# Layer-1 adaLN modulation steps spread through the layer-0 FFN-in loop of a two-layer hybrid diffusion trunk

## The chip, the cores and the metric

One Trainium2 chip, one program on its 8 cores, without communication between them. Cores 0 to 3 each compute four prompt sequences of 256 tokens, cores 4 to 7 one sample of 1024 tokens each, so that every core has 1024 tokens of width 1024 and reads all weights itself. The metric is the time on the device of the slowest core, in microseconds. Before the change it is 1286.27 us, the median of two runs (1285.43 and 1287.11).

## What is computed

```python
for l in range(DEPTH):                       # DEPTH = 2, D_MODEL = 1024, D_FF = 2816
    mod = (jax.nn.silu(c) @ w_ada[l] + b_ada[l])          # 6 * 1024 columns
    xl, _ = _layer(xl, mod, ...)
y = _rms_norm(xl, g_final)

def _layer(x, mod, ...):
    sh1, sc1, ga1, sh2, sc2, ga2 = jnp.split(mod, 6, axis=-1)
    h = _rms_norm(x, g_norm1) * (1.0 + sc1) + sh1
    proj = h @ w_in                                       # four token mixers read its columns
    x = x + ga1 * (jnp.concatenate([ya, yb, yc, yd], axis=-1) @ w_out)
    h = _rms_norm(x, g_norm2) * (1.0 + sc2) + sh2
    gt, up = jnp.split(h @ w_ffn_in, 2, axis=-1)
    x = x + ga2 * ((jax.nn.silu(gt) * up) @ w_ffn_out)
    return x, s_new
```

The change bears on two of these products that run side by side: `h @ w_ffn_in` of layer 0 and `silu(c) @ w_ada[1]`, the modulation vector of layer 1.

## The kernel before

Activations lie transposed, with the 1024 features on 8 x 128 partitions and the tokens in two halves of 512. `x` stays in SBUF as f32 (`xT`), the normed input as bf16 (`hT`). All weights are f32 in HBM and are cast to bf16 by the transfers that load them, which GpSimd's queue (POOL) issues.

**The weight ring.** Weights pass through `wring`, 4 slots of 1 MB in bf16 (128 partitions x 4096). `build_weight_queue` (L371 to L387) lists all chunks in one order; chunk i lies in slot i mod 4. `w_get` gives the next chunk, `w_done` retires one and issues the chunk four places later. `w_issue` writes a key `wslotN`, so POOL waits until every reader of the slot's old chunk is through, and POOL takes its instructions strictly in order:

```python
            slot = i % NSLOT
            dst = dst_fn(wring[:, slot, :])
            for (sel, src) in parts:
                P.dma('pool', sel(dst), src, writes=['wslot%d' % slot])
```

A chunk `('ada', 1, cc)` is one transfer (512 columns of `w_ada[1]`, 1024 KB as bf16). A chunk `('ffi', l, jj)` has two parts of 512 KB, gate and up columns. Both write the same key, so POOL holds the second part back until the first has landed. A chunk `('ffo', l, ct, hf)` is one transfer of 704 KB.

**FFN-in.** `ffn(l)` (L1122) runs 11 turns `jj`. A turn takes one `ffi` chunk: for two column groups and two token halves, 8 matmuls for the gate (`fm_group`, L606 or L612), a SiLU on ScalarE (L1135), 8 matmuls for the up part, and a product on VectorE (L1139) into the bf16 array `act`. That is 64 matmuls of 512 columns in a turn. The four large PSUM banks go round.

**Modulation of layer 1.** After each turn of layer 0, `mod_a_dve(1, jj)` runs on VectorE one `tensor_scalar` (L521) and seven `scalar_tensor_tensor` (L526) of 128x512 over the `ada` chunk; the last of them writes `macc`. One turn later `mod_b(1, jj - 1)` sums `macc` over the partitions with four matmuls of one column (L538), and `mod_fin` adds the bias on VectorE (L557). After turn 10 both `ada` chunks 10 and 11 are worked off and both of their `mod_b` follow, ahead of FFN-out.

**FFN-out.** 16 chunks `ffo`, each 22 matmuls (L1160) and one gated residual on VectorE (L1163). Then follow the norm of layer 1 (`norm_mod`; squares on ScalarE, sums on TensorE at L457) and its mixers.

The order of the ring in FFN-in of layer 0 is `ffi 0, ada 0, ffi 1, ada 1, ..., ffi 10, ada 10, ada 11, ffo ...`. The engines meet only through semaphores; each runs its own list in the order in which the program text emits it.

Of the kernel before, what the change touches and what calls it, by code (L numbers as in the profile page):

```python
# [9 lines left out]
ALU = mybir.AluOpType  # L10
# [213 lines left out]
def build_program(debug=None, stop_after=None, stop_sub=None):  # L224
# [19 lines left out]
    with contextlib.ExitStack() as st:  # L244
        P = Prog(nc, st)
# [19 lines left out]
        silu_f = T("silu_f", [128, 8], F32)  # L265
        onecol = T("onecol", [128, 2], BF16)
        macc = T("macc", [128, 2, 512], BF16)
# [62 lines left out]
        def build_weight_queue():  # L330
            defs = {}
            for l in range(DEPTH):
                wa = d_wada[l].rearrange("(kt p) c -> p kt c", p=128)
                for cc in range(12):
                    defs[('ada', l, cc)] = (lambda s: s.rearrange("p (kt c) -> p kt c", kt=8),
                                            [(lambda v: v, wa[:, :, cc * 512:(cc + 1) * 512])])
                wi = d_win[l]
                for ti in range(2):
                    parts = []
                    for s4 in range(4):  # L340
                        c0 = 1280 + s4 * 256 + ti * 128
                        parts.append((lambda v, s4=s4: v[:, :, s4, :], wi[:, c0:c0 + 128].rearrange("(kt p) c -> p kt c", p=128)))
                    defs[('rqk', l, ti)] = (lambda s: s.rearrange("p (kt s c) -> p kt s c", kt=8, s=4), parts)
                    parts = []
                    for s2 in range(2):
                        c0 = 2304 + s2 * 256 + ti * 128
                        parts.append((lambda v, s2=s2: v[:, :, s2, :], wi[:, c0:c0 + 128].rearrange("(kt p) c -> p kt c", p=128)))
                    defs[('rvg', l, ti)] = (lambda s: s[:, 0:2048].rearrange("p (kt s c) -> p kt s c", kt=8, s=2), parts)
                defs[('conv', l)] = (lambda s: s.rearrange("p (kt c) -> p kt c", kt=8),
                                     [(lambda v: v, wi[:, 0:512].rearrange("(kt p) c -> p kt c", p=128))])  # L350
                defs[('gmlp', l)] = (lambda s: s.rearrange("p (kt c) -> p kt c", kt=8),
                                     [(lambda v: v, wi[:, 512:1024].rearrange("(kt p) c -> p kt c", p=128))])
                defs[('pool', l)] = (lambda s: s[:, 0:2048].rearrange("p (kt c) -> p kt c", kt=8),
                                     [(lambda v: v, wi[:, 1024:1280].rearrange("(kt p) c -> p kt c", p=128))])
                wo = d_wout[l].rearrange("(kt p) c -> p kt c", p=128)
                for hh in range(2):
                    defs[('wo', l, hh)] = (lambda s: s.rearrange("p (kt c) -> p kt c", kt=8),
                                           [(lambda v: v, wo[:, :, hh * 512:(hh + 1) * 512])])
                wf = d_wfi[l].rearrange("(kt p) f -> p kt f", p=128)
                for jj in range(11):  # L360
                    parts = []
                    for two in range(2):
                        c0 = two * 2816 + jj * 256
                        parts.append((lambda v, two=two: v[:, :, two, :], wf[:, :, c0:c0 + 256]))
                    defs[('ffi', l, jj)] = (lambda s: s.rearrange("p (kt two c) -> p kt two c", kt=8, two=2), parts)
                wfo = d_wfo[l].rearrange("(j p) c -> p j c", p=128)
                for ct in range(8):
                    for hf in range(2):
                        defs[('ffo', l, ct, hf)] = (lambda s: s[:, 0:2816].rearrange("p (j c) -> p j c", j=22),
                                                    [(lambda v: v, wfo[:, :, ct * 128:(ct + 1) * 128])])  # L370
            order = []  # L371
            order += [('ada', 0, cc) for cc in range(4)]
            order += [('rqk', 0, 0), ('rvg', 0, 0)] + [('ada', 0, cc) for cc in range(4, 8)]
            order += [('rqk', 0, 1), ('rvg', 0, 1)] + [('ada', 0, cc) for cc in range(8, 12)]
            order += [('pool', 0), ('conv', 0), ('gmlp', 0)]
            order += [('wo', 0, 0), ('wo', 0, 1)]
            for jj in range(11):
                order.append(('ffi', 0, jj))
                order.append(('ada', 1, jj))
            order.append(('ada', 1, 11))  # L380
            order += [('ffo', 0, ct, hf) for hf in range(2) for ct in range(8)]
            order += [('rqk', 1, 0), ('rvg', 1, 0), ('rqk', 1, 1), ('rvg', 1, 1), ('pool', 1), ('conv', 1), ('gmlp', 1),
                      ('wo', 1, 0), ('wo', 1, 1)]
            order += [('ffi', 1, jj) for jj in range(11)] + [('ffo', 1, ct, hf) for hf in range(2) for ct in range(8)]
            assert len(order) == len(defs)
            for cid in order:
                wq_add(cid, defs[cid][0], defs[cid][1])  # L387
# [15 lines left out]
        def w_get(cid, ahead=0):  # L403
            i = wnext['i'] + ahead
            assert wchunks[i][0] == cid, (wchunks[i][0], cid)
            while wstate['issued'] <= i:
                w_issue()
            slot, dst = wkeys[cid]
            return dst, 'wslot%d' % slot

        def w_done():
            wnext['i'] += 1
            w_issue()
            while wstate['issued'] < min(len(wchunks), wnext['i'] + NSLOT):
                w_issue()
# [101 lines left out]
        def mod_a_dve(l, cc):  # L517
            wv, wk = w_get(('ada', l, cc))
            r = 2 + cc % 2
            acc = ntmp[:, r, :]  # L520
            P.op('dve', lambda e: e.tensor_scalar(out=acc, in0=wv[:, 0, :], scalar1=silu_f[:, 0:1], scalar2=None, op0=ALU.mult),  # L521
                 reads=[wk, 'silu_f'], writes=['ntmp%d' % r])
            for kt in range(1, 8):
                last = (kt == 7)
                dst = macc[:, cc % 2, :] if last else acc
                P.op('dve', lambda e, kt=kt, dst=dst: e.scalar_tensor_tensor(  # L526
                    out=dst, in0=wv[:, kt, :], scalar=silu_f[:, kt:kt + 1], in1=acc, op0=ALU.mult, op1=ALU.add),
                    reads=[wk, 'silu_f', 'ntmp%d' % r], writes=['macc%d' % (cc % 2)] if last else ['ntmp%d' % r])
            w_done()

        def mod_b(l, cc):
            if l == 1:
# [589 lines left out]
        def ffn(l):  # L1122
# [1 line left out]
            act = A.alloc(BF16, [128, 22, 1024])  # L1124
            sgt = A.alloc(F32, [128, 2, 512])
            for jj in range(11):
                wv, wk = w_get(('ffi', l, jj))
                for j2 in range(2):
                    j = jj * 2 + j2
                    for half in range(2):  # L1130
                        hs = slice(half * 512, (half + 1) * 512)
                        psG, pkG = ps_big()
                        fm_group(lambda kt, j2=j2, wv=wv: wv[:, kt, 0, j2 * 128:(j2 + 1) * 128], half, psG, pkG, wk)
                        r = half
                        rop('act', lambda e, psG=psG, r=r: e.activation(out=sgt[:, r, :], in_=psG[:], func=AF.Silu),  # L1135
                            reads=[pkG], writes=['sgt%d' % r])
                        psU, pkU = ps_big()
                        fm_group(lambda kt, j2=j2, wv=wv: wv[:, kt, 1, j2 * 128:(j2 + 1) * 128], half, psU, pkU, wk)
                        rop('dve', lambda e, psU=psU, r=r, j=j, hs=hs: e.tensor_tensor(out=act[:, j, hs], in0=psU[:], in1=sgt[:, r, :],  # L1139
                                                                                     op=ALU.mult),  # L1140
                            reads=[pkU, 'sgt%d' % r], writes=['act%d_%d' % (j, half)])
                w_done()
                if l == 0:
                    mod_a(1, jj)
                    if jj >= 1:
                        mod_b(1, jj - 1)
                    if jj == 10:
                        mod_a(1, 11)
            if l == 0:
                mod_b(1, 10)  # L1150
                mod_b(1, 11)
            for half in range(2):
                hs = slice(half * 512, (half + 1) * 512)
                for ct in range(8):
# [3 lines left out]
                    def mm(e, pst=pst, wv=wv, hs=hs):  # L1158
# [5 lines left out]
                        out=xT[:, ct, hs], in0=pst[:], scalar=mod_l[l][:, 40 + ct:41 + ct], in1=xT[:, ct, hs], op0=ALU.mult, op1=ALU.add),  # L1164
                        reads=[pk, 'modp%d_5' % l, 'xh%d_%d' % (ct, half)], writes=['xh%d_%d' % (ct, half)])
                    w_done()

        stage = {'n': 0}

# [4 lines left out]
        try:  # L1174
# [28 lines left out]
            for half in range(2):  # L1203
                hs = slice(half * 512, (half + 1) * 512)
                for kt in range(8):
                    r = kt % 2
# [174 lines left out]
```

How the kernel before makes its waits and increments, by code:

```python
            def f(e):  # L119
                for item in self.streams[name]:
                    if item[0] == 'wait':
                        e.wait_ge(sems[item[1]], item[2])
                    elif item[0] == 'op':
                        ins = item[1](e)
                        ins.then_inc(sems[item[2]], 1)
                    else:
                        _, out, in_, s, kw = item
                        e.dma_start(out=out, in_=in_, **kw).then_inc(sems[s], 16)
```

## Time and profile before

| | us |
|---|---|
| median of two runs | 1286.27 |
| the profiled execution, its own time | 1287.54 |
| span of its slowest core (core 7) | 1285.7 |
| span of its fastest core (core 1) | 1265.9 |
| TensorE busy on core 7 | 954.5 (74%) |
| VectorE busy | 471.7 (37%) |
| ScalarE busy | 321.0 (25%) |
| GpSimd busy | 206.0 (16%) |

All times in the rows further down count from the first instruction of the core. A timeline row gives start, length, engine, line and operation of a run of like instructions; brackets at its end give how long the engine sat idle ahead of it and what released it. For a transfer, the row on POOL is its issue; the time to landing is listed apart. One hundred matmuls of 512 columns take about 22 us at the full TensorE clock and the double at half of it.

### The profile page before, as it was taken

How to read it: one execution, taken by the hardware profiler on the slowest of the kernel's cores; microseconds unless marked ns; L12 is line 12 of the kernel's file. 1: busy time of each engine (PE TensorE's matmuls, PEld its weight loads, DVE VectorE, ACT ScalarE, POOL GpSimd, SP SyncE). 2: the span in 40 equal slices, each digit the busy share in tenths (PEclk: the TensorE clock that was granted, in tenths of full speed). 3: DMA queues.
4: the chain of work that ended last, by engine and by line, in shares of the span. 5: the costliest groups of instructions: out<-in, count | busy, mean ns of one | idle time of the engine just before them, and what ended most of it. 6: DMA issues, size and time to landing. Idle time of an engine off the chain costs nothing.

```text
span 1285.7 us, 13611 instructions; the slowest of 8 cores (1265.9 to 1285.7 us)
## 1 busy us (share of the span) xinstructions
PE 954.5 (74%) x4528; PEld 426.9 (33%) x4528; DVE 471.7 (37%) x758; ACT 321.0 (25%) x534; POOL 206.0 (16%) x175
## 2 busy tenths in 40 slices
PE   0638668558487988985987474855838799999895
PEld 0304324223142433432433042422314244444342
DVE  0054442553134544556111546465413422111114
ACT  1264033211524311110001632421152431111003
POOL 1010201074000111111221100007400101111220
PEclk9568678689587989998999586868958799999998
DMA  9993756622024498899999741312202535656993
GB/s 238 122 134 53 79 95 98 92 33 33 1 33 66 56 122 111 122 133 131 117 127 92 100 59 44 49 27 33 33 1 33 66 40 75 82 58 66 121 147 133
DMA packets 207507, 104.71 MB, mean 81 GB/s; under 512 B 122576, under 2 KB 203472, under 8 KB 206800
## 3 DMA queue, kind: packets, MB, share of 16 engines
q0 software_dynamic: 196848, 87.76, 57.7%
q1 hardware_dynamic: 10592, 16.09, 3.9%
q8 instruction: 38, 0.62, 0.2%
q14 instruction: 29, 0.24, 0.1%
HBM read 186.35 MB, written 5.24 MB: 149 GB/s over the span
## 4 chain that ended last, share of the span: by engine, by line
PE 59%; DMA 15%; DVE 11%; ACT 7%; issue 6%; DVEq 1%; POOL 0%; ACTq 0%; POOLq 0%; SPq 0%
PE ps L612 27%; PE ps L1160 9%; DMA wring<-w_ffn_in 5%; PE ps L1112 5%; PE ps L992 5%; DMA wring<-w_ffn_out 4%; DMA wring<-w_ada 4%; PE ps L457 2%; DMA arena<-tabs 2%; PE ps L606 2%; PE ps L508 2%; ACT hT L480 1%; PE ps L688 1%; PE ps L1064 1%; DVE ntmp L526 1%
## 5 line engine op out<-in xcount | busy, mean ns | idle before, releaser
L612 PE MATMUL ps<-hT,wring 128*128 128x512 bf16 x1888 | 442.4, 396 | 25.0 <-DMA wring<-w_ffn_in 18.4
L612 PEld LDWEIGHTS ps<-hT,wring 128*128 128x128 bf16 x1888 | 190.9, 102 | 267.9 <-issue 66.7
L1160 PE MATMUL ps<-arena,wring 128*128 128x512 bf16 x704 | 160.8, 391 | 12.3 <-DMA wring<-w_ffn_out 12.1
L1139 DVE TENSOR_TENSOR arena<-ps,arena 128x512 bf16<-128x512 f32 x88 | 60.4, 691 | 201.2 <-PE ps L612 167.1
L1135 ACT ACTIVATE arena<-ps 128x512 f32<-128x512 f32 x88 | 52.3, 597 | 266.1 <-PE ps L612 255.6
L455 ACT ACTIVATE sqb<-xT_sb 128x512 bf16<-128x512 f32 x80 | 44.4, 617 | 240.5 <-PE ps L457 170.7
L1160 PEld LDWEIGHTS ps<-arena,wring 128*128 128x128 bf16 x704 | 70.0, 100 | 102.5 <-issue 25.9
L128 POOL DMA_DIRECT2D wring<-w_ffn_in x44 | 40.0, 909 | 394.8 <-DMA wring<-w_ffn_in 133.9
L1163 DVE SCALAR_TENSOR_TENSOR xT_sb<-ps,mod,xT_sb 128x512 f32<-128x512 f32 x32 | 24.0, 751 | 149.4 <-PE ps L1160 149.4
L992 PE MATMUL ps<-arena 128*128 128x512 bf16 x248 | 58.9, 402 | 20.8 <-DVE arena L984 20.8
L128 POOL DMA_DIRECT2D wring<-w_ffn_out x32 | 43.0, 1345 | 165.4 <-PE ps L1160 98.3
L128 POOL DMA_DIRECT2D wring<-w_in x30 | 26.2, 876 | 233.1 <-DMA wring<-w_in 81.5
L508 PE MATMUL ps<-wring,silu_c 128*1 128x512 bf16 x96 | 32.3, 502 | 37.3 <-DMA wring<-w_ada 37.3
L1112 PE MATMUL ps<-yTm,wring 128*128 128x512 bf16 x256 | 58.6, 393 | 1.2 <-ACT yTm L942 1.2
L526 DVE SCALAR_TENSOR_TENSOR ntmp<-wring,silu_f,ntmp 128x512 f32<-128x512 bf16 x72 | 54.1, 751 | 8.2 <-DVE ntmp L526 0.9
L477 DVE SCALAR_TENSOR_TENSOR ntmp<-xT_sb,modA,rs_n 128x512 f32<-128x512 f32 x64 | 43.2, 748 | 37.0 <-ACT rs_n L461 20.1
L649 PE MATMUL ps<-arena,spbf_sb 128*128 128x512 bf16 x32 | 13.4, 420 | 51.5 <-DVE arena L671 51.5
L457 PE MATMUL ps<-sqb,ones_bf 128*128 128x512 bf16 x80 | 34.5, 501 | 18.8 <-ACT sqb L455 16.9
L606 PE MATMUL ps<-hT,wring 128*128 128x512 bf16 x96 | 37.7, 503 | 13.8 <-ACT hT L480 8.7
L128 POOL DMA_DIRECT2D wring<-w_ada x24 | 21.4, 895 | 151.2 <-PE ps L650 74.3
L778 PE MATMUL ps<-arena 128*128 128x128 bf16 x32 | 8.0, 250 | 47.3 <-DVE arena L766 47.2
L992 PEld LDWEIGHTS ps<-arena 128*128 128x128 bf16 x248 | 24.9, 101 | 54.9 <-issue 28.6
(146 smaller groups left out, 902.6 us busy)
## 6 DMA issues: line engine op xcount, KB each, us to landing
wring<-w_ada POOLq DMA_DIRECT2D x24, 1024.0 KB, 12.9
wring<-w_ffn_in POOLq DMA_DIRECT2D x44, 512.0 KB, 6.0
wring<-w_ffn_out POOLq DMA_DIRECT2D x32, 704.0 KB, 13.1
wring<-w_in POOLq DMA_DIRECT2D x24, 256.0 KB, 4.9
xT_sb<-xT SPq DMA_DIRECT2D x8, 512.0 KB, 14.6
arena<-tabs SPq DMA_DIRECT2D x4, 1024.0 KB, 5.6
wring<-w_in POOLq DMA_DIRECT2D x4, 1024.0 KB, 13.3
wring<-w_out POOLq DMA_DIRECT2D x4, 1024.0 KB, 9.0
```

Of the source, the lines that this page charges most:

```text
L128: e.dma_start(out=out, in_=in_, **kw).then_inc(sems[s], 16)
L455: P.op('act', lambda e, kt=kt, r=r: e.activation(out=sqb[:, r, :], in_=xT[:, kt, hs], func=AF.Square), reads=['xh%d_%d' % (kt, half)], wri ...
L457: P.op('pe', lambda e, kt=kt, r=r: e.matmul(pst[:], lhsT=ones_bf[:], rhs=sqb[:, r, :], start=(kt == 0), stop=(kt == 7)), reads=['sqb%d' % ...
L508: ins = e.matmul(prow[0:1, :], lhsT=silu_c[:, kt:kt + 1], rhs=wv[:, kt, :], start=(kt == 0), stop=(kt == 7))
L526: P.op('dve', lambda e, kt=kt, dst=dst: e.scalar_tensor_tensor(out=dst, in0=wv[:, kt, :], scalar=silu_f[:, kt:kt + 1], in1=acc, op0=ALU.mu ...
L606: tok = P.op('pe', lambda e, kt=kt: e.matmul(pst[:], lhsT=wv_kt_fn(kt), rhs=hT[:, kt, hs], start=(kt == 0), stop=(kt == 7)), reads=[wk, 'h ...
L612: ins = e.matmul(pst[:], lhsT=wv_kt_fn(kt), rhs=hT[:, kt, hs], start=(kt == 0), stop=(kt == 7))
L992: rop('pe', lambda e, pst=pst, r=r, ti=ti, half=half, k=k, kk=kk: e.matmul(pst[:].rearrange("p (s x) -> p s x", s=2), lhsT=dg[:, r, kk, :] ...
L1112: ins = e.matmul(pst[:], lhsT=wv[:, kt, c4 * 128:(c4 + 1) * 128], rhs=yT[:, kt, hs], start=(kt == 0), stop=(kt == 7))
L1135: rop('act', lambda e, psG=psG, r=r: e.activation(out=sgt[:, r, :], in_=psG[:], func=AF.Silu), reads=[pkG], writes=['sgt%d' % r])
L1139: rop('dve', lambda e, psU=psU, r=r, j=j, hs=hs: e.tensor_tensor(out=act[:, j, hs], in0=psU[:], in1=sgt[:, r, :], op=ALU.mult), reads=[pkU ...
L1160: ins = e.matmul(pst[:], lhsT=wv[:, j, :], rhs=act[:, j, hs], start=(j == 0), stop=(j == 21))
```

## The change

In layer 0's FFN-in loop the eight VectorE steps on the `ada` chunk of a turn are no longer emitted behind the turn, but in pairs behind each of the turn's four products. For this the ring's order becomes `ada 0, ffi 0, ada 1, ffi 1, ...`: both chunks of a turn are held through the turn and retired at its end, the `ada` chunk first. After turn 10 only `ada` chunk 11 is worked off ahead of FFN-out, and its `mod_b` moves behind the fourth column tile of FFN-out.

```diff
             for jj in range(11):
+                order.append(('ada', 1, jj))
                 order.append(('ffi', 0, jj))
-                order.append(('ada', 1, jj))
             order.append(('ada', 1, 11))
...
+        def mod_steps(l, cc):
+            wv, wk = w_get(('ada', l, cc))
+            r = 2 + cc % 2
+            acc = ntmp[:, r, :]
+            steps = []
+            steps.append(lambda: P.op('dve', lambda e: e.tensor_scalar(out=acc, in0=wv[:, 0, :], scalar1=silu_f[:, 0:1], scalar2=None,
+                                                                     op0=ALU.mult), reads=[wk, 'silu_f'], writes=['ntmp%d' % r]))
+            for kt in range(1, 8):
+                last = (kt == 7)
+                dst = macc[:, cc % 2, :] if last else acc
+                steps.append(lambda kt=kt, dst=dst, last=last: P.op('dve', lambda e: e.scalar_tensor_tensor(
+                    out=dst, in0=wv[:, kt, :], scalar=silu_f[:, kt:kt + 1], in1=acc, op0=ALU.mult, op1=ALU.add),
+                    reads=[wk, 'silu_f', 'ntmp%d' % r], writes=['macc%d' % (cc % 2)] if last else ['ntmp%d' % r]))
+            return steps
...
             for jj in range(11):
-                wv, wk = w_get(('ffi', l, jj))
+                steps = []
+                if l == 0:
+                    steps = mod_steps(1, jj)
+                    wv, wk = w_get(('ffi', l, jj), ahead=1)
+                else:
+                    wv, wk = w_get(('ffi', l, jj))
...
+                        for _ in range(2):
+                            if steps:
+                                steps.pop(0)()
+                while steps:
+                    steps.pop(0)()
                 w_done()
                 if l == 0:
-                    mod_a(1, jj)
+                    w_done()
                     if jj >= 1:
                         mod_b(1, jj - 1)
-                    if jj == 10:
-                        mod_a(1, 11)
+            if l == 0:
+                for st_ in mod_steps(1, 11):
+                    st_()
+                w_done()
             if l == 0:
                 mod_b(1, 10)
-                mod_b(1, 11)
...
                     w_done()
+                    if l == 0 and half == 0 and ct == 3:
+                        mod_b(1, 11)
```

On VectorE, one turn of the loop before the change (L1139 is the product of gate and up, L521 and L526 are the eight modulation steps):

```order
168 L1139 TENSOR_TENSOR arena<-ps,arena 128x512 x4
169 L521 TENSOR_SCALAR ntmp<-wring,silu_f 128x512
170 L526 SCALAR_TENSOR_TENSOR ntmp<-wring,silu_f,ntmp 128x512 x6
171 L526 SCALAR_TENSOR_TENSOR macc<-wring,silu_f,ntmp 128x512
172 L1139 TENSOR_TENSOR arena<-ps,arena 128x512 x4
```

The same turn after it (L1159 is the product now, L536 and L541 the eight steps):

```order
168 L1159 TENSOR_TENSOR arena<-ps,arena 128x512
169 L536 TENSOR_SCALAR ntmp<-wring,silu_f 128x512
170 L541 SCALAR_TENSOR_TENSOR ntmp<-wring,silu_f,ntmp 128x512
171 L1159 TENSOR_TENSOR arena<-ps,arena 128x512
172 L541 SCALAR_TENSOR_TENSOR ntmp<-wring,silu_f,ntmp 128x512 x2
173 L1159 TENSOR_TENSOR arena<-ps,arena 128x512
174 L541 SCALAR_TENSOR_TENSOR ntmp<-wring,silu_f,ntmp 128x512 x2
175 L1159 TENSOR_TENSOR arena<-ps,arena 128x512
176 L541 SCALAR_TENSOR_TENSOR ntmp<-wring,silu_f,ntmp 128x512
177 L541 SCALAR_TENSOR_TENSOR macc<-wring,silu_f,ntmp 128x512
```

The steps stand two by two behind the products, and the last two still stand behind the turn's last product.

On POOL's queue, the loads of the last turns and the first of FFN-out before the change:

```order
50 L128 DMA wring<-w_ffn_in 128x8x256 x2
51 L128 DMA wring<-w_ada 128x8x512
52 L128 DMA wring<-w_ffn_in 128x8x256 x2
53 L128 DMA wring<-w_ada 128x8x512 x2
54 L128 DMA wring<-w_ffn_out 128x22x128 x16
```

The same place after it:

```order
50 L128 DMA wring<-w_ada 128x8x512
51 L128 DMA wring<-w_ffn_in 128x8x256 x2
52 L128 DMA wring<-w_ada 128x8x512
53 L128 DMA wring<-w_ffn_in 128x8x256 x2
54 L128 DMA wring<-w_ada 128x8x512
55 L128 DMA wring<-w_ffn_out 128x22x128 x16
```

In every turn the `ada` transfer now stands ahead of the two parts of `ffi`; the number of transfers is the same.

On TensorE, the end of FFN-in before the change (L538 sums `macc`, L1160 is FFN-out):

```order
183 L612 MATMUL ps<-hT,wring 128x512 x64
184 L538 MATMUL ps<-onecol,macc 128x1 x12
185 L1160 MATMUL ps<-arena,wring 128x512 x352
```

And after it (L627, L553 and L1186 are the same three):

```order
183 L627 MATMUL ps<-hT,wring 128x512 x64
184 L553 MATMUL ps<-onecol,macc 128x1 x8
185 L1186 MATMUL ps<-arena,wring 128x512 x88
186 L553 MATMUL ps<-onecol,macc 128x1 x4
187 L1186 MATMUL ps<-arena,wring 128x512 x264
```

The last four of the twelve small matmuls stand behind four chunks of FFN-out.

## Rows read from the trace of the kernel before

**Rows 1.** Cores: span and mean granted TensorE clock.

```profile
core 1: 1265.9 us, clock 0.854
core 7: 1285.7 us, clock 0.840
```

**Rows 2.** The chain that ended last, by line, on core 7.

```profile
PE ps L612 27%; PE ps L1160 9%; DMA wring<-w_ffn_in 5%; PE ps L1112 5%; PE ps L992 5%; DMA wring<-w_ffn_out 4%; DMA wring<-w_ada 4%; PE ps L457 2%; DMA arena<-tabs 2%; PE ps L606 2%; PE ps L508 2%; ACT hT L480 1%; PE ps L688 1%; PE ps L1064 1%; DVE ntmp L526 1%
```

**Rows 3.** TensorE's timeline on core 7, FFN-in and FFN-out of layer 0.

```profile
446.35 13.97 PE L612 MATMUL ps<-hT,wring 128*128 128x512 bf16 x64 [1.55 <-DMA wring<-w_ffn_in]
...
480.32 0.24 PE L538 MATMUL ps<-onecol,macc 128*128 128x1 bf16 x4
481.15 13.97 PE L612 MATMUL ps<-hT,wring 128*128 128x512 bf16 x64 [0.59 <-DMA wring<-w_ffn_in]
494.96 0.24 PE L538 MATMUL ps<-onecol,macc 128*128 128x1 bf16 x4
500.80 15.28 PE L612 MATMUL ps<-hT,wring 128*128 128x512 bf16 x64 [5.60 <-DMA wring<-w_ffn_in]
...
519.27 15.66 PE L612 MATMUL ps<-hT,wring 128*128 128x512 bf16 x64 [3.11 <-DMA wring<-w_ffn_in]
...
582.71 13.97 PE L612 MATMUL ps<-hT,wring 128*128 128x512 bf16 x64
596.52 0.24 PE L538 MATMUL ps<-onecol,macc 128*128 128x1 bf16 x4
604.08 0.25 PE L538 MATMUL ps<-onecol,macc 128*128 128x1 bf16 x4 [7.32 <-DVE mod L557]
611.21 0.24 PE L538 MATMUL ps<-onecol,macc 128*128 128x1 bf16 x4 [6.88 <-DVE mod L557]
611.54 30.89 PE L1160 MATMUL ps<-arena,wring 128*128 128x512 bf16 x132
...
700.38 1.03 PE L457 MATMUL ps<-sqb,ones_bf 128*128 128x512 bf16 x4
```

**Rows 4.** VectorE's timeline on core 7 behind turn 10.

```profile
596.86 0.69 DVE L1139 TENSOR_TENSOR arena<-ps,arena 128x512 bf16<-128x512 f32 x1 [2.76 <-PE ps L538]
597.47 0.48 DVE L521 TENSOR_SCALAR ntmp<-wring,silu_f 128x512 f32<-128x512 bf16 x1
598.05 5.03 DVE L526 SCALAR_TENSOR_TENSOR ntmp<-wring,silu_f,ntmp 128x512 f32<-128x512 bf16 x6
```

**Rows 5.** POOL's timeline on core 7: issues of the weight transfers.

```profile
431.62 1.02 POOL L128 DMA_DIRECT2D wring<-w_ffn_in  x1 [29.61 <-PE ps L612]
...
481.19 1.03 POOL L128 DMA_DIRECT2D wring<-w_ffn_in  x1 [6.21 <-PE ps L538]
490.23 0.87 POOL L128 DMA_DIRECT2D wring<-w_ffn_in  x1 [8.01 <-DMA wring<-w_ffn_in]
...
495.83 1.02 POOL L128 DMA_DIRECT2D wring<-w_ffn_in  x1 [3.86 <-PE ps L538]
509.00 0.87 POOL L128 DMA_DIRECT2D wring<-w_ffn_in  x1 [12.15 <-DMA wring<-w_ffn_in]
```

**Rows 6.** `ada` transfers of FFN-in, core 7: size, median time to landing.

```profile
wring<-w_ada POOLq DMA_DIRECT2D x10, 1024.0 KB, 12.4
```

**Rows 7.** The same on core 1.

```profile
wring<-w_ada POOLq DMA_DIRECT2D x10, 1024.0 KB, 11.4
```

**Rows 8.** One issue on core 7, at 545.4 us, and the range of all in FFN-in.

```profile
wring<-w_ada POOLq DMA_DIRECT2D x1, 1024.0 KB, 10.1
...
DMA to landing us min/median/max: 5.9/10.1/14.6
```

**Rows 9.** The four `ffo` transfers issued on core 7 between 590 and 613 us.

```profile
wring<-w_ffn_out POOLq DMA_DIRECT2D x4, 704.0 KB, 10.0
```

**Rows 10.** Core 7: turns 2-9, FFN-out: PE, PEld, DVE, ACT, POOL, PEclk, DMA, GB/s.

```profile
446.35:582.71 136.36, 119.55 (x544) 53.14 (x545) 66.28 (x103) 19.11 (x32) 21.25 (x24) 0.94 0.91 124
...
611.54:700.38 88.84, 82.29 (x353) 35.41 (x354) 11.43 (x16) 2.52 (x4) 20.06 (x16) 0.94 1.27 116
```

## The prediction

> **What bounds the kernel now.** I read the spans of the cores first. Core 7 is the slowest with 1285.7 us [rows 1]; its rows are used below, and the others run the same program. The chain that ended last, by line, says that TensorE's matmuls set most of the time, with the weight transfers next: 5% waiting for `w_ffn_in`, 4% for `w_ffn_out`, and 1% for the modulation steps on VectorE [rows 2]. The stretch that the change touches is FFN-in and FFN-out of layer 0. In TensorE's timeline the reader is to see two things [rows 3]. First, turn 2 starts at 446.35 and turn 10 at 582.71, so eight turns take 136.36 us, or 17.05 each, while one turn of 64 matmuls takes 13.97 us at full clock; the difference is waits for `w_ffn_in`, up to 5.60 us, and turns of 15.28 and 15.66 us behind the longer waits. The stretch's granted clock is 0.94 [rows 10], so parts of it ran at the lower of the two levels. Second, behind turn 10 TensorE waits 7.32 and 6.88 us for the modulation of chunks 10 and 11, and FFN-out begins only at 611.54. FFN-out itself takes 88.84 us [rows 10].
>
> **Why FFN-in waits.** POOL's issues show the loop [rows 3, 5]. A turn's last matmul ends near 480.3, its slot comes free, and part one of the `ffi` chunk two turns later is issued at 481.19. Part two follows at 490.23, when part one has landed, and TensorE starts on that chunk at 500.80. So from the end of turn a to the readiness of turn a+2 passes a chain c of 0.87 + 9.04 + 10.57 = 20.5 us; the next one is 0.87 + 13.17 + 10.27 = 24.3 us (494.96 to 519.27). Turn a+1 runs within it. Two turns take one chain and one turn of matmuls, which gives a period T = (c + PE) / 2. With a mean PE of 14.94 us (119.55 us in eight turns [rows 10]), 17.05 us says that c is now 19.2 us on average.
>
> **The change, part by part.**
>
> *Steps spread through the turn.* A step costs 0.84 us (5.03 for six), the first 0.48 [rows 4]. Two steps and a product are 2.4 us, and a product comes up every 13.97 / 4 = 3.5 us, so VectorE keeps pace. The steps behind the turn cost TensorE nothing in turns 0 to 9 either, since four PSUM banks cover the 6 us. Worth: 0.
>
> *The gap behind turn 10.* Today 611.54 - 596.76 = 14.8 us. After the change TensorE still waits once for chunk 10's last step: from the last matmul to the product 0.3 us, product 0.6, two steps 1.6 [rows 4], together 2.5 us. Chunk 11's eight steps (0.48 + 7 x 0.84 = 6.4 us) then run under the first two chunks of FFN-out. Gain at this place: 12.3 us.
>
> *What FFN-out gives back.* Today three of its chunks are issued in or ahead of the gap and have landed when it starts. After the change only chunk 0 has: chunks 1 and 2 are issued when turn 10's slots come free, 2.6 us behind its last matmul. Chunk 1 lands 10.0 us later [rows 9], at 12.6, TensorE has finished chunk 0 at 2.5 + 4.8 = 7.3 (132 matmuls in 30.89 us are 5.1 per chunk, 4.8 at full clock) and waits 5.5 us with its start-up. Of the 12.3 us, 6.8 are left. Bounds: 0 left, as the whole of FFN-out is near what the transfers give (88.84 us against 16 x 4.8 = 76.8 of matmuls), and 12.3, if chunk 1 lands in time.
>
> *The ring's new order.* Here the cost lies. At the end of a turn POOL now stands first at the `ada` transfer, which waits for the last VectorE step on the old `ada` chunk. So nothing is issued for 2.6 us behind the last matmul instead of 0.87 (0.3 + 0.6 + 1.6 + 0.1 for the hand-over). Then come `ada` and part one of `ffi` together, 1.5 MB; part two waits until part one has landed behind the `ada` transfer. Before, part one went first, over the rest of an older `ada` transfer, and the new `ada` ran beside TensorE's turn with nobody waiting for it. No row shows `ada` and part one issued together from an idle queue, but part two and `ada`, the same 1.5 MB issued 0.87 us apart, stand in each turn: 0.87 + 12.4 = 13.3 us on core 7, 0.87 + 11.4 = 12.3 on core 1, at least 0.87 + 10.1 = 11.0, at most 0.87 + 14.6 = 15.5 [rows 5 to 8]. I take 12.3, the lower median, since a longer period thins out the load of 124 GB/s [rows 10]. Hand-over to part two 0.5 us. Part two to TensorE's start: 10.57 and 10.27 in the rows, 5.9 at least [rows 8]; with an empty queue ahead of it I take 7.2. Sum: c = 2.6 + 12.3 + 0.5 + 7.2 = 22.6 us, bounds 2.6 + 11.0 + 0.6 + 5.9 = 20.1 and 2.6 + 15.5 + 0.5 + 10.5 = 29.1.
>
> Here a rule speaks against my sum. The Trainium skill, page "DMA: Bandwidth & Descriptors", section "Anatomy of one DMA — SWDGE (gpsimd) path", gives a transfer issued by GpSimd as 2.0 us plus its bytes at 436 GB/s. As an estimate by that rule, with the f32 bytes read, 3.15 MB take 9.2 us and part two 4.4, so c would be 16.7, T 15.8 and the kernel some 16 us faster than now. The trace disagrees: 12.4 us for one `ada` transfer, and never under 10.1 [rows 6, 8]. The page marks its table as taken with one core streaming, and here all eight load.
>
> **Sum.** *First turn that waits*: turn 0's last matmul ends at about 430.75 (0.87 ahead of POOL's 431.62 [rows 5]); turn 2 starts at 446.35, 15.6 later. With c = 22.6 it starts 7.0 us later. *Eight turns*: T = (22.6 + 14.9) / 2 = 18.75 instead of 17.05, 8 x 1.7 = 13.6. *End*: -6.8. In total 7.0 + 13.6 - 6.8 = +13.8 us on the profiled execution's 1287.54 us, which lies 1.3 above the median; on the median 1286.3 + 13.8 = **1300 us**. In general the sum is 5c - 99.2, so it turns at c = 19.8 us. A chain of 20.1, the lower bound, is already past it.
>
> What the layer does afterwards (norm, mixers, layer 1) keeps its instructions and its order; it starts later by the same amount. `mod_b` of chunk 11 inside FFN-out is 0.24 us.
>
> **Rivals.**
>
> 1. *The ring turns slower* (the forecast, c from 21 to 25): 1292 to 1312 us. For it: POOL's order and POOL's waits are in the program itself. Chance 0.58.
> 2. *The shared rate sets the period, not the order.* FFN-in moves 124 GB/s and FFN-out 116 on core 7 [rows 10], nearly alike though their transfers differ, which looks like a common limit. Then a longer wait at the head of the queue is made up by faster transfers, c stays near 20, T at 17.0 to 17.3: first turn +4.5, turns 0 to +2, end -6.8: 1284 to 1291 us, no change. Against it: single `ada` transfers differ from 10.1 to 14.6 us. Chance 0.22.
> 3. *Faster*: the gap's 12.3 us are kept whole because chunk 1 of FFN-out lands in time, with c at its lower bound of 20.1 and turns at 13.97 us (T = 17.0): 4.5 - 12.3 = -7.8, 1278 us. One thing decides: whether a pair of transfers issued into an empty queue lands within 11 us; from c = 19.8 down the kernel gains. The rule of the page named above would be its extreme. Chance 0.08, of which 0.02 for more than 2%.
> 4. *Much slower*: all cores now pause and load at the same moments, the transfers are at their upper end and every second turn runs partly at the low clock: c = 26, T = 20.8 with PE 15.66: 10.4 + 30 - 6.8 = +34, 1320 us. For it: behind waits of 3.11 and 5.60 us the turns took 15.66 and 15.28 us [rows 3]. Chance 0.12.
>
> **Range and chances.** 1284 to 1314 leaves out most of rivals 3 and 4, about 0.18; the forecast's own range is 1292 to 1312. A change of 2%, about what a measurement of this kernel can tell from none, means under 1260.5 or over 1312: faster 0.02, same 0.86, slower 0.12.
>
> **What would show each step.** In the profile after: TensorE idle for about 30 us between the starts of turns 2 and 10, where it is 136.36 - 119.55 = 16.8 us now [rows 10], in waits of L627 for `w_ffn_in`, with turn 2 starting 7 us later in relation to turn 0; POOL's `w_ada` issue 2.6 us behind a turn's last matmul and released by VectorE; its second `w_ffn_in` issue 12 to 13 us behind the `ada` issue. Behind turn 10 one wait of 2.2 us on VectorE in place of 14.2. In FFN-out a wait of about 5 us for `w_ffn_out` ahead of its second chunk. The forecast is wrong if the period of turns 2 to 10 stays at 17 us, or if part one of `ffi` does not land behind `ada` but before it.

## The result and the profile after

The changed kernel takes 1.0245 times as long as the kernel before, 95% interval [1.0211, 1.0279], from 11 and 10 runs: medians 1319.4 and 1287.1 us. That is slower by about 31 us, where the forecast was 14. The direction was right and the size was not.

In some executions, whatever the kernel, the cores of one die run at a lower clock; the ratios leave these out, and the profile of e1 below, where it was cores 0 to 3, is read from cores 4 to 7 alone.

Cores of the changed kernel, span and granted clock:

```profile
core 1: 1317.8 us, clock 0.846
core 7: 1317.2 us, clock 0.835
```

I stay on core 7, as before; its span grew by 31.5 us, and core 1, the fastest before [rows 1], now ends last by 0.6. TensorE's timeline on core 7, to be laid beside [rows 3]:

```profile
444.21 0.24 PE L553 MATMUL ps<-onecol,macc 128*128 128x1 bf16 x4
454.45 16.08 PE L627 MATMUL ps<-hT,wring 128*128 128x512 bf16 x64 [9.99 <-DMA wring<-w_ffn_in]
470.36 0.24 PE L553 MATMUL ps<-onecol,macc 128*128 128x1 bf16 x4
470.47 13.97 PE L627 MATMUL ps<-hT,wring 128*128 128x512 bf16 x64
...
497.37 16.79 PE L627 MATMUL ps<-hT,wring 128*128 128x512 bf16 x64 [12.85 <-DMA wring<-w_ffn_in]
514.00 0.24 PE L553 MATMUL ps<-onecol,macc 128*128 128x1 bf16 x4
514.10 13.97 PE L627 MATMUL ps<-hT,wring 128*128 128x512 bf16 x64
...
555.33 0.24 PE L553 MATMUL ps<-onecol,macc 128*128 128x1 bf16 x4
555.43 13.97 PE L627 MATMUL ps<-hT,wring 128*128 128x512 bf16 x64
569.25 0.24 PE L553 MATMUL ps<-onecol,macc 128*128 128x1 bf16 x4
577.70 15.89 PE L627 MATMUL ps<-hT,wring 128*128 128x512 bf16 x64 [8.21 <-DMA wring<-w_ffn_in]
...
616.55 15.25 PE L627 MATMUL ps<-hT,wring 128*128 128x512 bf16 x64 [8.97 <-DMA wring<-w_ffn_in]
631.64 0.24 PE L553 MATMUL ps<-onecol,macc 128*128 128x1 bf16 x4
634.33 0.24 PE L553 MATMUL ps<-onecol,macc 128*128 128x1 bf16 x4 [2.45 <-DVE mod L572]
634.56 4.91 PE L1186 MATMUL ps<-arena,wring 128*128 128x512 bf16 x22
648.74 7.15 PE L1186 MATMUL ps<-arena,wring 128*128 128x512 bf16 x22 [9.27 <-DMA wring<-w_ffn_out]
...
730.73 1.03 PE L457 MATMUL ps<-sqb,ones_bf 128*128 128x512 bf16 x4
```

Before the change, turn 1 on core 7 ended with these small matmuls, 1.8 us ahead of turn 2 (446.35 [rows 3]):

```profile
444.55 0.24 PE L538 MATMUL ps<-onecol,macc 128*128 128x1 bf16 x4
```

The turns come in pairs now. An even turn starts behind a wait of 8 to 13 us and runs partly at the lower clock (15.25 to 16.79 us instead of 13.97), the odd one follows at once. Turn 2 starts 10.2 us behind turn 1's end (1.8 before); from there to turn 10 pass 162.10 us (136.36 before). Behind turn 10 one wait of 2.45 us stands in place of the two of 14.2, and ahead of FFN-out's second chunk one of 9.27. From turn 10's end to the norm pass 99.1 us, 103.9 before [rows 3]. Together that is 8.4 us ahead of turn 2, 25.7 in the eight turns, 1.3 in turn 10 itself, and 4.8 given back behind it: 30.6 of the 31.5 us. The stretches of turns 2 to 9 and of FFN-out, columns as in [rows 10]:

```profile
454.45:616.55 162.10, 121.17 (x544) 53.43 (x545) 67.06 (x105) 19.14 (x32) 21.45 (x24) 0.87 0.76 104
634.56:730.73 96.17, 79.61 (x358) 34.56 (x357) 17.07 (x25) 2.52 (x4) 21.86 (x17) 0.95 1.32 119
```

TensorE's own work has hardly changed (121.17 us against 119.55); the turns carry 104 GB/s instead of 124. The page's groups, over both layers, say the same: the idle time ahead of FFN-in's matmuls rose from 25.0 to 59.7 us, ahead of FFN-out's from 12.3 to 24.6 (each page of the profile is that of its slowest core, 7 before and 1 after). Before:

```profile
L612 PE MATMUL ps<-hT,wring 128*128 128x512 bf16 x1888 | 442.4, 396 | 25.0 <-DMA wring<-w_ffn_in 18.4
...
L1160 PE MATMUL ps<-arena,wring 128*128 128x512 bf16 x704 | 160.8, 391 | 12.3 <-DMA wring<-w_ffn_out 12.1
```

After:

```profile
L627 PE MATMUL ps<-hT,wring 128*128 128x512 bf16 x1888 | 441.9, 396 | 59.7 <-DMA wring<-w_ffn_in 52.6
...
L1186 PE MATMUL ps<-arena,wring 128*128 128x512 bf16 x704 | 159.9, 389 | 24.6 <-DMA wring<-w_ffn_out 24.6
```

Where the waits come from stands in POOL's timeline on core 7 (compare [rows 5]):

```profile
473.62 0.87 POOL L128 DMA_DIRECT2D wring<-w_ada  x1 [9.28 <-DVE mod L572]
474.49 0.88 POOL L128 DMA_DIRECT2D wring<-w_ffn_in  x1
486.79 0.87 POOL L128 DMA_DIRECT2D wring<-w_ffn_in  x1 [11.42 <-DMA wring<-w_ffn_in]
487.66 0.88 POOL L128 DMA_DIRECT2D wring<-w_ada  x1
488.52 0.90 POOL L128 DMA_DIRECT2D wring<-w_ffn_in  x1
505.61 0.88 POOL L128 DMA_DIRECT2D wring<-w_ffn_in  x1 [16.20 <-DMA wring<-w_ffn_in]
...
558.59 0.87 POOL L128 DMA_DIRECT2D wring<-w_ada  x1 [10.24 <-DVE mod L572]
559.54 0.87 POOL L128 DMA_DIRECT2D wring<-w_ffn_in  x1
570.83 0.87 POOL L128 DMA_DIRECT2D wring<-w_ffn_in  x1 [10.42 <-DMA wring<-w_ffn_in]
572.50 0.87 POOL L128 DMA_DIRECT2D wring<-w_ada  x1 [0.80 <-DVE mod L572]
```

Turn 6 ends at 555.33. Its `ada` slot is refilled at 558.59, 3.3 us later, when VectorE is through; part two of the next `ffi` chunk goes out at 570.83, when part one has landed behind `ada`; TensorE starts turn 8 at 577.70. The chain is 3.3 + 12.2 + 6.9 = 22.4 us. For turn 4 it is 3.3 + 13.2 + 10.6 = 27.0 (470.36, 473.62, 486.79, 497.37). And for an odd turn `ada` and part one leave directly behind part two of the even one (487.66 behind 486.79), three transfers in a row, and the next part two waits until 505.61, 17.9 us. The two parts two, issued at 486.79 (even chunk) and at 505.61 (odd chunk), took this long to land:

```profile
wring<-w_ffn_in POOLq DMA_DIRECT2D x1, 512.0 KB, 10.4
...
wring<-w_ffn_in POOLq DMA_DIRECT2D x1, 512.0 KB, 5.9
```

The even chunk's landing at 497.2 released turn 4 at 497.37. The odd chunk had landed at 511.5, 2.6 us before turn 5 began at 514.10. TensorE waits for the even chunks only; the odd ones are ready just before their turn comes.

VectorE's end of turn 6, where the 3.3 us arise:

```profile
555.67 0.69 DVE L1159 TENSOR_TENSOR arena<-ps,arena 128x512 bf16<-128x512 f32 x1 [1.25 <-PE ps L553]
556.28 0.74 DVE L541 SCALAR_TENSOR_TENSOR ntmp<-wring,silu_f,ntmp 128x512 f32<-128x512 bf16 x1
557.13 0.75 DVE L541 SCALAR_TENSOR_TENSOR macc<-wring,silu_f,ntmp 128x512 bf16<-128x512 bf16 x1
```

The last step ends at 557.88, and POOL's transfer begins 0.7 us behind it.

### The profile page after: what moved, and what is told of

Same layout as the page of the kernel before. It is cut to its first block, busy times and chain, and to the rows that moved or that the text cites. A ratio compares the mean times of both kernels' runs of the same rounds, so it can differ in the third digit from the quotient of the medians.

```text
span 1317.8 us, 13611 instructions; the slowest of 8 cores (1298.0 to 1317.8 us)
## 1 busy us (share of the span) xinstructions
PE 949.0 (72%) x4528; PEld 423.5 (32%) x4528; DVE 471.6 (36%) x758; ACT 320.9 (24%) x534; POOL 204.4 (16%) x175
## 4 chain that ended last, share of the span: by engine, by line
PE 55%; DMA 19%; DVE 10%; ACT 7%; issue 7%; DVEq 1%; POOL 0%; ACTq 0%; POOLq 0%; SPq 0%
PE ps L627 26%; DMA wring<-w_ffn_in 7%; PE ps L1186 7%; DMA wring<-w_ffn_out 6%; PE ps L1127 4%; PE ps L1007 4%; DMA wring<-w_ada 3%; PE ps L457 2%; DMA arena<-tabs 2%; PE ps L621 2%; PE ps L508 2%; ACT hT L480 1%; PE ps L703 1%; PE ps L1079 1%; DVE arena L864 1%
## 5 line engine op out<-in xcount | busy, mean ns | idle before, releaser
L627 PE MATMUL ps<-hT,wring 128*128 128x512 bf16 x1888 | 441.9, 396 | 59.7 <-DMA wring<-w_ffn_in 52.6
L627 PEld LDWEIGHTS ps<-hT,wring 128*128 128x128 bf16 x1888 | 190.7, 102 | 302.1 <-issue 100.6
L1186 PE MATMUL ps<-arena,wring 128*128 128x512 bf16 x704 | 159.9, 389 | 24.6 <-DMA wring<-w_ffn_out 24.6
L1159 DVE TENSOR_TENSOR arena<-ps,arena 128x512 bf16<-128x512 f32 x88 | 60.8, 691 | 236.6 <-PE ps L627 217.7
L1186 PEld LDWEIGHTS ps<-arena,wring 128*128 128x128 bf16 x704 | 69.6, 100 | 113.9 <-issue 37.4
L541 DVE SCALAR_TENSOR_TENSOR ntmp<-wring,silu_f,ntmp 128x512 f32<-128x512 bf16 x72 | 53.8, 747 | 4.1
## 6 DMA issues: line engine op xcount, KB each, us to landing
wring<-w_ffn_out POOLq DMA_DIRECT2D x32, 704.0 KB, 14.9
wring<-w_in POOLq DMA_DIRECT2D x4, 1024.0 KB, 12.8
```

The lines of the kernel that those rows point to most:

```text
L541: steps.append(lambda kt=kt, dst=dst, last=last: P.op('dve', lambda e: e.scalar_tensor_tensor(out=dst, in0=wv[:, kt, :], scalar=silu_f[:, ...
L627: ins = e.matmul(pst[:], lhsT=wv_kt_fn(kt), rhs=hT[:, kt, hs], start=(kt == 0), stop=(kt == 7))
L1186: ins = e.matmul(pst[:], lhsT=wv[:, j, :], rhs=act[:, j, hs], start=(j == 0), stop=(j == 21))
```

## The experiments

My theory was *queue order*: POOL's strict order, with `ada` ahead of `ffi` and its slot given back late, lengthens the chain c, the time from a turn's end until the chunk of the turn two later is ready. Rivals: *spread steps* (the steps between the products, or holding both chunks to the turn's end, cost the time) and *shared rate* (together the cores load what they can, whatever the order). Each run below gives the ratio to the kernel before, run on the same chip in the same session. The last three columns are worked out from TensorE's timelines: wait ahead of turn 2, period of turns 2 to 10, and time from turn 10's end to the norm, in us, mean over the eight cores (over cores 4 to 7 for e1).

| kernel | ratio [95%] | wait | period | end |
|---|---|---|---|---|
| before | 1 | 1.1 | 16.73 | 101.2 |
| changed | 1.0245 [1.0211, 1.0279] | 10.2 | 19.66 | 98.2 |
| e1 old ring order | 0.9975 [0.992, 1.003] | 0.9 | 16.67 | 96.7 |
| e2 new ring order alone | 1.0503 [1.0408, 1.0598] | 15.1 | 22.12 | 102.2 |
| e3 early steps | 1.0108 [0.9989, 1.0228] | 8.0 | 17.33 | 93.3 |
| e4 the same | 1.0098 [1.0058, 1.0137] | 8.2 | 17.05 | 94.1 |
| e5 changed, parts together | 1.0023 [0.9968, 1.0078] | 6.1 | 17.07 | 98.7 |
| e6 before, parts together | 0.9858 [0.9731, 0.9986] | 0.1 | 13.95 | 103.9 |
| e7 changed end alone | 1.0007 [0.9954, 1.0061] | 0.9 | 16.60 | 98.2 |
| e8 thin `ada` | 1.0033 [1.0000, 1.0066] | 4.7 | 16.86 | 95.9 |
| e9 filled waits | 1.0218 [1.0147, 1.0289] | 10.6 | 19.43 | 95.5 |
| e10 e1 and parts together | 0.9813 [0.9703, 0.9923] | 0.1 | 13.95 | 98.7 |
| e11 as e10 | 0.9804 [0.9759, 0.9848] | 0.1 | 13.93 | 99.6 |
| e12 as e6 | 0.9809 [0.9762, 0.9855] | 0.1 | 13.91 | 103.6 |

**e1, the ring's old order under the spread steps.**

```diff
+                order.append(('ffi', 0, jj))
                 order.append(('ada', 1, jj))
-                order.append(('ffi', 0, jj))
...
-                    steps = mod_steps(1, jj)
-                    wv, wk = w_get(('ffi', l, jj), ahead=1)
+                    wv, wk = w_get(('ffi', l, jj))
+                    steps = mod_steps(1, jj, ahead=1)
```

> The changed kernel with the ring's old order (ffi ahead of ada in every turn); the steps on VectorE stay spread through the turn, and the end of FFN-in stays as changed. Theory 'queue order': the chain from a turn's end to the readiness of the turn two later goes back to about 19 us and the period of turns 2 to 10 from 19.7 to about 17 us; with the shorter gap behind turn 10 kept, 1280 to 1287 us. Rival 'spread steps' (the steps between the products, or the later retirement of both chunks, cost the time): the period stays at 19 us or more and the time over 1310 us.

The period went back to 16.7 us and the time to that of before, within an interval of about 0.6% to either side. The spread steps cost nothing that this can tell, and the theory of the spread steps falls.

**e2, the new order without the spread steps.**

```diff
-                wv, wk = w_get(('ffi', l, jj))
+                wv, wk = w_get(('ffi', l, jj), ahead=(1 if l == 0 else 0))
...
-                w_done()
                 if l == 0:
                     mod_a(1, jj)
+                w_done()
+                if l == 0:
```

> The kernel before with the ring's new order alone: ada ahead of ffi, both retired behind the eight steps, which stay behind the turn's last product. Theory 'queue order': the ada transfer now waits 0.3 + 0.6 + 6.4 + 0.8 = 8.1 us behind a turn's last matmul where the changed kernel waits 3.3, so the chain grows from 24.4 to about 29 us, the period to about 22 us, and the time to about 1340 us (1330 to 1350). Rival 'spread steps': without spread steps the time stays at about 1286 us.

+5.0%, or about 1352 us, at the top of what was expected; the period of 22.1 us is the expected one. On core 0 turn 2 ends and POOL issues `ada` 8.5 us later:

```profile
470.21 0.24 PE L538 MATMUL ps<-onecol,macc 128*128 128x1 bf16 x4
```

```profile
478.71 0.87 POOL L128 DMA_DIRECT2D wring<-w_ada  x1 [13.49 <-DVE arena L1139]
```

So the order does the harm, and the spread steps do part of the repair, by giving the slot back after 3.3 us instead of 8.5.

**e3 and e4, nothing but a product behind the last matmul.**

```diff
-                        for _ in range(2):
+                        for _ in range(4):
                             if steps:
                                 steps.pop(0)()
```

> The changed kernel with the eight steps behind the first two of a turn's four products (four each), so that nothing but a product stands on VectorE behind the last matmul; both chunks are still retired at the turn's end. Theory 'queue order', by its first term: POOL's ada issue moves from 3.3 to about 0.9 us behind the last matmul, the chain shortens by 2.4 us, the period by 1.2 us, the time by about 12 us, to 1306 us. Rival 'shared rate' (the loads of all cores set the period): what is issued earlier lands no earlier, no change, 1315 to 1322 us.

> The changed kernel with the eight steps behind the first two of a turn's four products (four each), and the ada chunk retired as soon as they are through, so that POOL issues the ada transfer of the turn two later in the middle of a turn and part one of ffi at its end. Theory 'queue order': nobody waits for ada at a turn's end any more, part one goes 0.9 us behind the last matmul, the chain is 18 to 20 us as before the change, the period 16.5 to 17 us; with the shorter gap, 1275 to 1287 us. Rival 'shared rate with pairs of turns' (any holding back of loads to turn ends costs): 1295 us or more.

The premise of e4 was mistaken: where `w_done` stands in the program text doesn't matter as long as POOL's order and its waits stay, and the traces of e3 and e4 show the same instructions on every engine. In e3 already POOL issues `ada` ahead of the turn's end; on core 1 turn 2 ends at 463.27:

```profile
461.79 0.87 POOL L128 DMA_DIRECT2D wring<-w_ada  x1 [5.38 <-DVE arena L1159]
464.15 0.87 POOL L128 DMA_DIRECT2D wring<-w_ffn_in  x1 [1.48 <-PE ps L553]
```

So the two are one kernel measured twice, +1.0%. The period fell by 2.3 to 2.6 us where 1.2 were expected: not only was the late slot gone, but `ada` had a lead on part one. The wait ahead of turn 2 fell only from 10 to 8 us. The late slot and the lead together are worth about 1.4 of the 2.45%; what the late slot is worth alone isn't separated.

**e5 and e6, both parts of an `ffi` chunk issued together**, in the changed kernel and in the kernel before. TensorE waits for both; a second edit, not printed here, lets a waiting instruction take a list of transfers.

```diff
-            for (sel, src) in parts:
-                P.dma('pool', sel(dst), src, writes=['wslot%d' % slot])
+            if cid[0] == 'ffi' and cid[1] == 0:
+                wk_ = 'wslot%d' % slot
+                toks = [P.dma('pool', parts[0][0](dst), parts[0][1], writes=[wk_])]
+                for (sel, src) in parts[1:]:
+                    toks.append(P.dma('pool', sel(dst), src))
+                P.res_w[wk_] = toks
+            else:
+                for (sel, src) in parts:
+                    P.dma('pool', sel(dst), src, writes=['wslot%d' % slot])
...
```

> The changed kernel with part two of an ffi chunk of layer 0 issued right behind part one, without waiting for its landing (TensorE waits for both). Theory 'queue order', by its last term: the chain becomes 3.3 + about 12.5 + 3.3 = 19 us instead of 24.4, the period (19 + 14.5) / 2 = 17 us, the time about 1295 us (1288 to 1302). Rival 'shared rate': the same bytes take the same time, the period stays above 19 us, 1312 us or more.

> The kernel before with part two of an ffi chunk of layer 0 issued right behind part one. If the wait between the parts is a cost of its own wherever it stands, the chain shortens by the hand-over and start-up of part two, 3 to 4 us, and the period falls from 16.7 toward 15 us: 1272 to 1280 us. Rival 'shared rate': at 17 us a turn the cores already take what they can get together, the period stays at 16.5 to 17 us: 1283 to 1288 us.

e5 came back to the time of before (1.0023), within what was expected. e6 went further than I had thought: the period is 13.95 us, so TensorE doesn't wait in the loop at all. One stretch of e12, the same kernel (core 4), with columns as above:

```profile
444.00:570.00 126.00, 125.02 (x612) 57.07 (x609) 75.75 (x120) 21.50 (x36) 24.22 (x27) 1.00 1.20 151
```

TensorE is busy for 125.02 of 126 us, at full clock, and the transfers carry 151 GB/s; the other cores show 148 to 152 in the same stretch, all at a granted clock of 1.00. The theory of the shared rate falls for FFN-in: 124 GB/s in the kernel before was not a limit. The waits that I had read there as waits for memory were waits of POOL for the landing of part one.

**e7, the end of the change alone.**

```diff
-            if l == 0:
-                mod_b(1, 10)
-                mod_b(1, 11)
...
                     w_done()
+                    if l == 0 and half == 0 and ct == 3:
+                        mod_b(1, 10)
+                        mod_b(1, 11)
```

> The kernel before with one edit: the small matmuls of chunks 10 and 11 move behind the fourth column tile of FFN-out, so that TensorE starts FFN-out right behind turn 10; turns and ring order are as before. It measures what the end of the change is worth alone. The gap of 14.8 us falls to about 0.3. As forecast, 6.8 of 12.3 us would be kept (about -8 us here: 1279 us). As the profile of the changed kernel reads (3 to 5 us kept), 1282 to 1284 us. If FFN-out of layer 0 is set by its loads, nothing: 1286 us.

No difference (1.0007). TensorE starts FFN-out 12 us sooner and gives it back there. Idle time ahead of FFN-out's matmuls on core 0, before and in e7:

```profile
L1160 PE MATMUL ps<-arena,wring 128*128 128x512 bf16 x352 | 78.7, 385 | 7.0 <-DMA wring<-w_ffn_out 6.8
```

```profile
L1157 PE MATMUL ps<-arena,wring 128*128 128x512 bf16 x345 | 83.1, 401 | 19.5 <-DMA wring<-w_ffn_out 19.1
```

The waits are 12.5 us longer and the matmuls take 4.4 us more: nothing is left on this core. Over the eight cores 3.0 us are left at the norm (101.2 to 98.2), less than the interval of about 0.5% (7 us) can tell.

**e8, a quarter of the `ada` bytes.** Layer 1's modulation is computed over slots that are only a quarter filled, so this part of the computation is left out; the steps are all there.

```diff
-                                            [(lambda v: v, wa[:, :, cc * 512:(cc + 1) * 512])])
+                                            [(lambda v: v, wa[:, :, cc * 512:(cc + 1) * 512])] if l == 0 else
+                                            [(lambda v: v[:, 0:2, :], wa[:, 0:2, cc * 512:(cc + 1) * 512])])
```

> The changed kernel whose layer-1 ada transfers load only the first quarter of each chunk (256 KB instead of 1024 KB; the steps still run over the whole slot, so layer 1's modulation is not the real one). Late retirement and order stay. Theory 'bytes ahead of part one': about 4.5 us less between the ada issue and the issue of part two (about 8 instead of 12.5 to 15), the chain near 19.5 us, the period about 17 us, the time about 1295 us (1288 to 1302). Rival 'late retirement alone': only a few us, 1310 us or more.

As expected. POOL's timeline on core 6: between the `ada` issue and that of part two lie 8.1 us instead of 12 to 17:

```profile
467.02 0.70 POOL L128 DMA_DIRECT2D wring<-w_ada  x1 [10.67 <-DVE mod L573]
467.71 0.89 POOL L128 DMA_DIRECT2D wring<-w_ffn_in  x1
475.17 0.88 POOL L128 DMA_DIRECT2D wring<-w_ffn_in  x1 [6.56 <-DMA wring<-w_ffn_in]
```

The slot comes as late as in the changed kernel, and yet 2.1 of the 2.45% are gone. The lateness alone costs little when few bytes go ahead of part one. The run takes these bytes out of the loop altogether; that their place matters, with all bytes kept, is what e1 shows. The shares of e3 (1.4) and e8 (2.1) add up to more than the whole, so they are not parts of a sum.

**e9, the clock.**

```diff
+                if l == 0 and jj in (1, 3, 5, 7, 9):
+                    def fillmm(e):
+                        for q_ in range(32):
+                            ins = e.matmul(ps[7][:], lhsT=hT[:, q_ % 8, 0:128], rhs=hT[:, q_ % 8, 0:512],
+                                           start=(q_ % 8 == 0), stop=(q_ % 8 == 7))
+                        return ins
+                    P.op('pe', fillmm, reads=hT_all, writes=['ps7'])
```

> The changed kernel with 32 matmuls of 512 columns on ready operands (result not used, spare PSUM bank) behind turns 1, 3, 5, 7 and 9, about 7 us at full clock each, inside waits of 8 to 14 us for w_ffn_in. Theory 'clock': the turns behind these waits, 15.3 to 16.8 us now, run in about 14 us, the other terms stay, the time falls by 5 x 1.9 = about 9 us, to 1309 us. Rival: the clock behind the waits is not what the filled waits decide, the turns stay at 15.3 us or more and the time at 1316 to 1325 us.

The clock came and the time hardly moved. On core 2, a turn behind a filled wait:

```profile
499.76 7.07 PE L1175 MATMUL ps<-hT 128*128 128x512 bf16 x32
508.91 13.97 PE L627 MATMUL ps<-hT,wring 128*128 128x512 bf16 x64 [2.08 <-DMA wring<-w_ffn_in]
522.72 0.24 PE L553 MATMUL ps<-onecol,macc 128*128 128x1 bf16 x4
525.68 13.97 PE L627 MATMUL ps<-hT,wring 128*128 128x512 bf16 x64 [2.72 <-DMA wring<-w_ffn_in]
```

Over all cores the even turns took 14.2 us instead of 15.9, from their start to the small matmul behind them. But the period fell only from 19.66 to 19.43 us, and the ratios 1.0218 and 1.0245 can't be told apart. My expectation counted the gain of all five even turns in full and left the other terms as they were. They did not stay: the odd turn, which followed at once before, now waits for its own chunk, 2.72 us here and 2.1 us in the mean of 32 odd turns. In the changed kernel the odd chunks had landed only 0.9 us before their turns in the mean, so there was little room for an even turn to become shorter.

The run is no clean measure of what the clock is worth, since the filling is sometimes late itself. On core 5 part two of turn 6's chunk was issued at 521.75 and landed 7.2 us later, at 528.95, while TensorE was busy with the filling until about 534:

```profile
526.97 7.07 PE L1175 MATMUL ps<-hT 128*128 128x512 bf16 x32
533.87 13.98 PE L627 MATMUL ps<-hT,wring 128*128 128x512 bf16 x64
```

In 17 of 40 places the filling ended visibly behind the landing, by up to 5.5 us, and over all 40 by 0.9 us in the mean.

**e10 to e12.** e10 is e1 with the edit of e5; e11 and e12 are e10 and e6 again.

> Spread steps and the changed end, the ring's old order, and both ffi parts issued together. If all costs of the change sit in POOL's queue, this one is at or below the kernel before: 1270 to 1282 us. If the shared rate of the cores sets FFN-in and FFN-out together, 1283 to 1288 us.

> The kernel of e10 once more, word for word (spread steps, changed end, old ring order, both ffi parts together), for a closer interval: turns at 13.9 us; ratio to before 0.981 as in e10, 1260 to 1270 us. If what e10 showed was chance, 0.99 or more.

> The kernel of e6 once more, word for word (before, with both ffi parts issued together and nothing else), beside e11: turns at 13.9 us. If spread steps and changed end are worth something once the loop no longer waits, this one is 4 to 6 us slower than e11; if FFN-out gives all of it back, equal.

Both beat both kernels: 0.9804 and 0.9809, intervals [0.9759, 0.9848] and [0.9762, 0.9855]. That is about 1262 us, lower than was expected of e10. Between the two no difference can be measured, though the intervals leave room for the 4 us by which e11 reaches the norm sooner behind turn 10 (99.6 against 103.6). The one edit in `w_issue` gives all of the gain that can be measured.

## Why the prediction was right or wrong

- *What bounds FFN-in*: the chain c over POOL's queue. Right wherever TensorE waits: a late slot (e2, e3), fewer bytes ahead (e8), no wait between the parts (e5) and the old order (e1) each move the period in the direction that c gives. In e6 and e10 to e12 the chain is short enough that the matmuls alone set the period.
- *Spread steps, 0*: right within the intervals (e1, and e11 against e12).
- *The chain c of 22.6 us, beside a turn of 14.9: here the step failed.* The forecast period was (22.6 + 14.9) / 2 = 18.75 us; on core 7 it was 162.10 / 8 = 20.26. The formula takes all turns as alike, with one c and the mean length of a turn. The mean length was right (14.9), but TensorE waited for the even chunks only, and the turns behind those waits are the slow ones. On core 7 two turns took 24.4 us of chain (turns 4, 6, 8 and 10 in the mean) and 16.1 us of the even turn, together 40.5 where 37.5 were forecast; over all eight cores 23.4 and 15.9, together 39.3.
- *The terms of c*, for these four chunks on core 7: the late slot 3.3 us, not 2.6, since POOL's hand-over behind VectorE takes 0.7 us and not 0.1. From the `ada` issue to that of part two 12.5 us, 12.8 forecast, so this term was right. Part two to TensorE's start 8.7 us, 7.2 forecast. The prediction looked only at what lay ahead of part two in the queue; but the odd chunk's `ada` and part one go out right behind the even chunk's part two. Over eight cores even parts two took 7.6 us to land with the next `ada` issued within 3.6 us behind them, and odd ones 6.2 us with nothing behind them for at least 7 us.
- *The odd chunks* stand close behind as a second limit. Their chain was 25.0 us to landing in the mean of 32 chunks, because from their `ada` issue to that of part two pass 13.4 to 18.0 us (15.3 in the mean). They wait for the landing of 2 MB instead of 1.5. Had the even turns been as fast as the odd ones, TensorE would have waited for the odd chunks instead, as in e9. The mistake of method was to size one chunk alone and to use it for all. A period that is 1.5 us longer costs 12 us in eight turns, the larger part of the miss.
- *First turn that waits*: +8.4 us, 7.0 forecast, by the same chain.
- *The gap behind turn 10*: one wait of 2.45 us is left, as forecast (2.5).
- *What FFN-out gives back*: 4.8 us kept on core 7, 6.8 forecast; chunk 1 was issued at 634.98 and TensorE started on it at 648.74, 13.8 us later, where 10.0 were counted. In the mean of the eight cores 3.0 us are kept, in the changed kernel and in e7 alike, and the time of e7 doesn't show them. The truth lies between the forecast and its bound "0 left".
- *Rivals*: the shared rate (0.22) was wrong; I had taken two like rates for a common limit. The fourth (0.12), a chain of 26 us with every second turn partly at the low clock, and 1320 us, is nearest to what came: the slow turns, every second one, and the time are as it said. That the time met it so closely is in part luck, since its chain and its mean turn (26 and 15.66) were both longer than the measured ones (24.4 behind the waits, 14.9). What the low clock alone costs isn't shown: e9 took most of it away and gained little, with the odd chunks as the next limit and its own late fillings. Its condition, that all cores pause at the same moments, was not tested. Whether the first chains of the loop (27.0 us for turn 4 on core 7, 22.4 for turn 8) are long for that reason stays open.
- *The other rule*: that of the Trainium skill, page "DMA: Bandwidth & Descriptors", section "Anatomy of one DMA — SWDGE (gpsimd) path", 2.0 us plus the bytes at 436 GB/s, would by estimate have made the change a gain of 16 us. The trace of the changed kernel does not agree with it either: part two alone took 5.5 us to land at best, against 4.4 by the rule, and `ada` with part one at least 10.8, against 9.2, and 13.1 in the mean.

## What to carry to other kernels

Where one queue issues all loads in order and stops at waits, follow the queue through one whole period: which transfer stands at its head, who frees its slot, and what of other chunks lies ahead; count the chunk that is issued second as well as the first, and the transfers behind the awaited one as well as those ahead of it. Put the load that the bounding engine waits for ahead of the one that only a side task needs. And before work is moved between engines to shorten such a wait, look whether the wait is one of memory or of the queue's own making: here a write key shared by two halves of a chunk cost 2%, more than all that the reordering could have won.

## What was not expected of the hardware

All eight cores together took 151 GB/s each into SBUF (f32 read, bf16 written) through FFN-in at full TensorE clock, without a wait, where 124 GB/s had looked like the limit. POOL's transfer began 0.7 us behind the end of the VectorE instruction that freed its slot. Filling waits of 8 to 14 us with 7 us of matmuls kept the turns behind them at 14.2 us in the mean instead of 15.9. A part two of 512 KB landed in 7.6 us in the mean when 1 MB more was issued up to 3.6 us behind it, and in 6.2 us when nothing was.
